# Sampled states in an mLSTM recurrence: seven instead of eight, begun one unit later, each load asked for ahead of a store

## What was changed

The list of units at which a state is taken becomes 17, 19, ... 29: seven states, each at an odd unit. The other 25 go to the projections, at the slots that the same formula gives for one state more. In the queue the load of state i + 2 now comes ahead of the store of state i, and each of these pairs stands at unit 26 + 2i instead of 25 + 2i. The load of the second pair of projection weights moves behind the last of them. The buffers of the later states are turned by one so that the rotation still fits.

```diff
+            STORED = []
             for n in range(H, NU):
                 if n % H == 0:
                     broadcast_rows(n // H)
...
                 load_key_value_rows(sp, n)
-                i = (n - 25) // 2
-                if n >= 25 and n % 2 == 1:
-                    pair_store(sp, i)
+                i = (n - 9 - EARLY_AT[0]) // 2
+                if i >= 0 and (n - 9 - EARLY_AT[0]) % 2 == 0:
                     if i >= 1:
                         pair_load(sp, i + 2)
-            for i in range(4, EARLY_STATES):
+                    pair_store(sp, i)
+                    STORED.append(i)
+            for i in range(len(STORED), EARLY_STATES):
+                pair_load(sp, i + 2)
                 pair_store(sp, i)
-                if i == EARLY_STATES - 1:
-                    load_pair(sp, PF + 1)
-                pair_load(sp, i + 2)
+            load_pair(sp, PF + 1)
...
-        EARLY_AT = (16, 18, 20, 22, 24, 26, 28, 30)
+        EARLY_AT = (17, 19, 21, 23, 25, 27, 29)
         EARLY_STATES = len(EARLY_AT)
 
         def state_buffer(i):
 
-            return i % 3 if i < EARLY_STATES + 3 else (2, 0, 1, 3)[(i - EARLY_STATES - 3) % 4]
+            return i % 3 if i < EARLY_STATES + 3 else (1, 2, 0, 3)[(i - EARLY_STATES - 3) % 4]
```

## The program it belongs to

```
def _mlstm_chunk_step(carry, inp):
    C, n, m = carry
    q, k, v, li, lf = inp
...
    num = jnp.einsum('bhts,bhsv->bhtv', sc, v) + dec[..., None] * jnp.einsum('bhvk,bhtk->bhtv', C, q)
    den = jnp.sum(sc, axis=-1) + dec * jnp.einsum('bhk,bhtk->bht', n, q)
    h = num / jnp.maximum(jnp.abs(den), jnp.exp(-m_row))[..., None]
...
    C_new = dc[..., None, None] * C + jnp.einsum('bhs,bhsv,bhsk->bhvk', ws, v, k)
```

## Baseline

| | before |
|---|---|
| time, median of 3 (lowest, highest) | 1713.94 us (1713.15, 1714.99) |
| the profiled execution's own time | 1714.51 us |
| its span in the profile | 1712.6 us |
| TensorE matmuls busy | 1692.2 us, 99% |
| VectorE / ScalarE / GpSimd busy | 962.3 / 588.1 / 519.8 us |
| granted TensorE clock, all 40 slices | 9 tenths or more |
| moved by DMA | 229.02 MB, mean 134 GB/s |

### One profiled run, no edit

How to read it: one execution, slowest core, us unless ns; L and a number is a source line. 1 busy time by engine, 2 the same in 40 slices (tenths; PEclk the granted TensorE clock), 3 DMA queues, 4 the chain that set the end, 5 groups by cost and what they waited for, 6 DMA issues and landing times.

```text
span 1712.6 us, 22684 instructions
## 1 busy us (share of the span) xinstructions
PE 1692.2 (99%) x8122; PEld 1293.1 (76%) x8122; DVE 962.3 (56%) x1920; ACT 588.1 (34%) x1441; POOL 519.8 (30%) x551
## 2 busy tenths in 40 slices
PE   9999999999999999999999999999999999999998
PEld 5577765888788888744458888888888888889643
DVE  0455554685766656474662653366436644566775
ACT  1421224554555233352321123431233134533312
POOL 0162200632232002152003561246414643222640
PEclk9999999999999999999999999999999999999999
DMA  8413654857765235541121342236234774845333
GB/s 278 141 63 92 130 110 79 261 173 173 216 176 169 86 96 143 167 174 49 63 97 50 68 123 81 70 99 171 84 102 104 178 213 119 290 150 164 123 112 112
DMA packets 306542, 229.02 MB, mean 134 GB/s; under 512 B 165119, under 2 KB 263455, under 8 KB 306038
## 3 DMA queue, kind: packets, MB, share of 16 engines
q1 hardware_dynamic: 220024, 197.66, 38.3%
q10 hardware_dynamic: 86406, 29.91, 6.9%
HBM read 178.46 MB, written 55.94 MB: 137 GB/s over the span
## 4 chain that ended last, share of the span: by engine, by line
PE 88%; issue 4%; DVE 4%; POOL 2%; ACT 1%; DMA 0%; ACTq 0%; DVEq 0%; POOLq 0%
PE PS L3869 49%; PE PS L2686 14%; PE PS L625 4%; PE PS L2222 3%; PE PS L309 3%; PE PS L414 3%; PE PS L2260 2%; PE PS L2233 2%; PE PS L2257 2%; PE PS L1029 1%; PE PS L1020 1%; PE PS L637 1%; DVE WK L788 1%; PE PS L1017 0%; PE PS L999 0%
## 5 line engine op out<-in xcount | busy, mean ns | idle before, releaser
L3869 PE MATMUL PS<-HT,RING 128*128 128x258 f32 (+2 forms) x1776 | 443.7, 382 | 1.2 <-issue 1.2
L3869 PEld LDWEIGHTS PS<-HT,RING 128*128 128x128 f32 x1776 | 329.3, 190 | 49.8 <-issue 5.7
L3947 ACT ACTIVATE BIG<-PS 128x256 f32<-128x256 f32 (+2 forms) x140 | 53.8, 384 | 409.3 <-PE PS L3869 400.8
L3869 PE MATMUL PS<-BIG,RING 128*128 128x258 f32 (+1 forms) x656 | 159.2, 382 | 2.2 <-DVE BIG L4041 2.2
L3869 PEld LDWEIGHTS PS<-BIG,RING 128*128 128x128 f32 x656 | 123.3, 190 | 20.6 <-DVE BIG L4041 2.6
L3869 PE MATMUL PS<-BIG,WK 128*128 128x258 f32 (+1 forms) x448 | 113.5, 384 | 1.1 <-DVE BIG L3333 1.1
L3869 PE MATMUL PS<-HT,CST 128*128 128x256 f32 (+2 forms) x432 | 109.9, 382 | 0.1
L2686 PE MATMUL PS<-BIG 128*128 128x512 f32 x232 | 106.5, 597 | 0.5 <-DVE BIG L4052 0.5
L3869 PEld LDWEIGHTS PS<-BIG,WK 128*128 128x128 f32 x448 | 82.6, 190 | 16.0 <-issue 4.5
L3869 PEld LDWEIGHTS PS<-HT,CST 128*128 128x128 f32 x432 | 79.8, 190 | 11.6 <-DVE BIG L4046 0.9
L625 PE MATMUL PS<-WK,RING 128*128 128x344 f32 x288 | 84.1, 452 | 0.0
(11 more groups left out here) (497 smaller groups left out, 3199.5 us busy)
## 6 DMA issues: line engine op xcount, KB each, us to landing
RING<-in_w_in_a SPq DMA_DIRECT2D x14, 1024.0 KB, 6.6
WK<-in_cache_mem_kv SPq DMA_DIRECT2D x56, 256.0 KB, 5.7
RING<-in_w_kv_b SPq DMA_DIRECT2D x12, 1024.0 KB, 5.3
RING<-in_w_in_b SPq DMA_DIRECT2D x12, 1024.0 KB, 5.6
WK<-in_cache_win SPq DMA_DIRECT2D x40, 256.0 KB, 5.3
window_key_value_rows<-WK ACTq DMA_DIRECT2D x148, 64.0 KB, 2.2
RING<-in_w_mkv SPq DMA_DIRECT2D x16, 512.0 KB, 5.2
BIG<-in_x_prompt SPq DMA_DIRECT2D x16, 512.0 KB, 3.2
```

What stands on the lines that cost most here:

```text
L3869: last = nc.tensor.matmul(PS[:, bank, 0:mid - lo], weight_block(u // 2, s, k), h_block(layer_of(u), u % 2, t, k), start=(k == 0 and j not ...
L3947: nc.scalar.activation(part(u, n2 if j == 0 else n1, lo, mid), PS[:, banks(u)[0], 0:mid - lo], ACT.Copy).then_inc(sig("projections_copied" ...
```

## Measured

Run time went up by 1.3%.

| | before | after |
|---|---|---|
| time, median (lowest, highest) | 1713.55 us (1713.12, 1714.99), 4 runs | 1735.33 us (1733.75, 1735.93), 4 runs |
| the profiled execution's own time | 1714.51 us | 1733.75 us |
| its span | 1712.6 us | 1731.9 us |
| TensorE matmuls busy | 1692.2 us | 1699.4 us |
| span less TensorE's busy time | 20.4 us | 32.5 us |

The ratio is 1.0127, with a 95% interval of 1.0113 to 1.014: the kernel became 21.8 us slower, where 2.7 us less had been forecast. The two profiled spans differ by 19.3 us: 12.1 us of it are gaps of TensorE, and 7.2 us are longer matmuls, though the number of matmuls is the same (8122).

The account below looks back on a forecast made before the run. TensorE was taken to bound the kernel, busy 1692.2 of 1712.6 us, so only its gaps could shrink. The sum was 1713.9 - 2.7 = 1711.2 us, with a range of 1709.0 to 1713.6 us.

Parts of the forecast that it names:

- the order of loads and stores stays as it was, moved by one state: Among the projections: queue order stays, moved by one state, and no TensorE work is added or removed.
- comes where other engines have room: Among the projections: the twenty-fifth state fits where other engines have room; no cost in us was given for it.
- 2.4 to 3.0 us of 3.4 us: Recurrence, 335 to 400 us: of TensorE's 3.4 us of gaps, 0.4 to 1.0 stay, so 2.4 to 3.0 are removed.
- 1.1 us earlier against its need: Recurrence: a state's load, hung on the store three states before, goes out some 1.1 us earlier against its need.
- the number of late loads: Recurrence: four late loads are left instead of five; ScalarE's waits of about 1.5 us become 0 to 1.3 us.
- strongest case against itself: Projections: transfers fall differently, the gap recurs at one or two states, giving back 2 x 2.2 us; no separate chance given.
- the gap at 457 us: Projections: a TensorE gap of 2.2 us in the kernel before, expected to stay, give or take.

## Looking back

### Why the prediction was wrong

**The main cause.** The gate of each of the four heads, on VectorE at the products 7, 35, 63 and 91 of the projections (groups of eight matmuls), needs the sums of that head's eight sampled states. Dropping one early state moved the last state of each head behind its gate: 7, 15, 23 and 31 came at the products 9, 37, 65 and 93. VectorE stood at the gate four times, 19.7 us in all (before: never), TensorE stood 17.2 us behind it, and its matmuls were 7.2 us longer because the granted clock fell to 0.50 with three of the stops. Moving state 7 to product 6 and the others to their former products, and leaving the rest of the change in, took the time from 1735.33 us to 1710.63 us; the two are from different sets of runs, in which the kernel before took 1713.55 and 1712.22 us. Dropping the eighth early state alone, with nothing else of the change, gave 1737.17 us beside 1712.22 us.

**The step that failed.** The prediction said that among the projections "the order of loads and stores stays as it was, moved by one state" and that the twenty-fifth state "comes where other engines have room". The order of the queue did stay. What it left out are the readers of a state's result that do not move with the states: the gates stand at fixed products. The same two products that are harmless for the transfers put four results behind their readers. A price of about zero stood where 24.4 us of stops and slower matmuls came.

**A stop of 5 us costs more than its length.** The prediction had no term for the clock. Behind the first stop the granted clock was 0.54 in one stretch of 5 us and 0.78 in the next, then 1.00 again; read by single microseconds it was 0.50 up to 422 us, 0.88 in the next and 1.00 from 423 us. The first eight matmuls then took 3.81 instead of 1.90 us. Per stop this added about 2.4 us (7.2 us over three). The fourth stop, of 1.84 us, was followed by eight matmuls in 2.01 us at a clock of 1.00. Eight matmuls took 1.90 us at a granted clock of 1.00 and 3.81 us at 0.50; the groups of 2.49, 2.98 and 3.55 us are those in which the clock came back, in the single microseconds that begin at 422, 480 and 541 us (0.88, 0.87 and 0.65).

**Why the whole of it reached TensorE.** ScalarE and VectorE took their work in program order here. GpSimd had state 7's product ready by 400.80 us, yet ScalarE, which stood idle for 4.26 us up to 408.70 us, did not begin the state's decay (line 1318) before 408.98 us, behind the copy of a TensorE product that it waited for. The state's sums stood behind that copy, a table load (1.28 us) and another gate's activation (1.06 us), and were ready only at 412.9 us; the sum that frees TensorE's next product stood in VectorE behind the waiting gate and the gate's own 4 us. Nothing behind the gate ran in VectorE in its 5.58 us of waiting. What the late result cost here was set by what stood ahead of it in these queues, and not by how many places it was late. With state 7 at product 8, one behind the gate, its sums began at 412.04 us, with product 9 at 411.98 us, behind the same activation: the stop was 5.9 us, and the kernel took 1717.12 us against 1710.63 us with product 6. At the fourth gate of the changed kernel the state was two products late as well, but ScalarE had no table load and no activation ahead of its sums: VectorE waited 3.13 us and TensorE stopped for 1.84 us.

**What was right.** The waits within the recurrence. The prediction read from the queue that a state's load hung on the finished state two before it, and said that the change would take 2.4 to 3.0 us of 3.4 us of TensorE's gaps away. In the stretch that it meant, from 335 to 400 us, they fell from 3.44 to 0.90 us, so 2.5 us went. It had estimated that a load would go out 1.1 us earlier against its need; for the first late state the load came 1.4 us earlier against the time at which ScalarE was ready for it, and ScalarE's wait fell by 1.0 us. It was too careful in the number of late loads: it expected four waits of up to 1.3 us in place of five, and there were two, of 1.36 and 0.97 us. With the new order alone and eight early states the kernel took 1708.8 us beside 1712.22 us before, a gain of 3.4 us. With the whole change and the states put ahead of their gates it took 1710.63 us, a gain of 1.6 us where 2.7 us had been forecast. So the new order carries the gain, and the later start and the dropped state add none to it.

**The other side.** The prediction's strongest case against itself was that the transfers fall differently and repeat, at one or two further states, a gap of TensorE of 2.2 us that the kernel before has at 457 us; it ended at 1715.6 us. It named the wrong thing to be late: in the changed kernel ScalarE never waited for a state's product between 395 and 640 us, so no state's transfer held it up. And the gap at 457 us, which the prediction left in place, went away: it is in none of the five kernels with a part of the change. It goes both with the old order (seven states) and with the old products (new order), so no single part can be named for it, and no run here separates them. The kernel before was profiled only once, so that the gap is there in each of its executions is not shown either.

**What stays open.** The changed kernel's other three runs took 1 to 2 us more than the profiled one, so 2.5 us of the 21.8 us between the medians have no line in a trace.

### What to carry to other kernels

When work is moved by one place in a software pipeline, look up every reader of its result, not only its buffers and its transfers, and compare the new place with each reader that does not move with it: one subtraction per head (9 against 7, 37 against 35) would have shown four results behind their readers here. Where the waiting engine also feeds TensorE and runs nothing past the waiting instruction, as VectorE did here for 5.58 us, the cost of a result behind its reader is to be read from what the two engines have in order around them: here 5.9 us for one place, and 1.84 us for two places where no table load and no activation stood ahead of the result. And a stop of TensorE of some 5 us is to be priced with the slower matmuls that follow it, here at 7.5 us instead of 5.

The gap that repeats at an even distance (412, 472, 531 and 591 us) was here a dependency that comes once per head. The releaser of all four waits at the gate was ScalarE's row sum of a state, and another place for that state removed them.

### What was not expected of the hardware

The granted clock fell with stops of TensorE of 5.04 to 5.90 us, seven times out of seven: three in the changed kernel, one with state 7 at product 8, and three with seven early states in the old order, where the first eight matmuls behind the stops took 3.81, 3.46 and 3.81 us instead of 1.90 us, at a clock of 0.50, 0.67 and 0.52 in the stretches of 5 us from 420, 480 and 540 us. It did not fall with the stops of 1.84 and 1.85 us of the same two kernels with seven early states, nor with the gap of 2.18 us at 457 us in the kernel before, after each of which eight matmuls took 2.01 us at a clock of 1.00. In the changed kernel it was already at 0.50 from 416.0 to 417.4 us, while TensorE still stood in its first stop, and back at 1.00 from 423 us; the matmuls had begun again at 417.47 us.
